# Small input columns projected together with z, in two blocks of 260 columns

**Trace summary.** The page is one execution under the profiler, slowest core; times in us unless marked ns, Lnnn a source line. Parts: engine busy times, 40 slices in busy tenths (PEclk is TensorE's granted clock), DMA queues, the critical chain, the costliest instruction groups (busy, mean ns, idle before and its releaser), DMA issues.

```text
span 3029.4 us, 38393 instructions
## 1 busy us (share of the span) xinstructions
PE 2350.1 (78%) x12552; PEld 1126.6 (37%) x12552; DVE 2182.9 (72%) x5443; ACT 1458.1 (48%) x4171; POOL 1244.5 (41%) x1168
## 2 busy tenths in 40 slices
PE   8998778767886788868786777867786677778887
PEld 4446344224432344324342344323332233223332
DVE  1464777678877878678877888778876778666664
ACT  3432454445665555435655555444543544444443
POOL 0000444444444444444444444444444455544442
PEclk9999899888998899989998989989898888889999
DMA  3431999999999999999999999999999999999998
GB/s 124 149 118 54 404 419 412 421 416 402 400 420 421 413 408 401 419 420 407 402 411 421 418 414 413 419 420 400 410 412 421 406 417 418 403 394 421 422 421 354
DMA packets 192325, 1154.57 MB, mean 381 GB/s; under 512 B 20736, under 2 KB 48000, under 8 KB 60544
## 3 DMA queue, kind: packets, MB, share of 16 engines
q0 software_dynamic: 147456, 1073.81, 85.8%
q1 hardware_dynamic: 30208, 56.32, 5.2%
q10 hardware_dynamic: 14464, 22.02, 2.0%
HBM read 1136.35 MB, written 15.73 MB: 380 GB/s over the span
## 4 chain that ended last, share of the span: by engine, by line
DMA 38%; PE 29%; DVE 12%; ACT 6%; issue 4%; POOL 3%; ACTq 0%; DVEq 0%; SPq 0%; another core or an unknown queue 0%; POOLq 0%
DMA ring_mem<-in_experts,work 37%; PE bank L1725 12%; DVE ring_mem L1413 6%; PE bank L1661 4%; POOL ring_mem L759 3%; PE bank L1446 3%; PE bank L1615 3%; PE bank L1709 2%; ACT work L1047 1%; ACT L1043 1%; ACT L934 1%; ACT work L1043 1%; PE bank L1593 1%; PE bank L1457 1%; ACT L988 1%
## 5 line engine op out<-in xcount | busy, mean ns | idle before, releaser
L759 POOL DMA_INDIRECT ring_mem<-in_experts,work x1024 | 1177.5, 1150 | 1465.6 <-PE bank L1726 1134.9
L1413 DVE CUSTOM_DVE_ANT_0 ring_mem<-ring_mem,work 128x1024 f32<-128x1024 f32 x1024 | 1250.9, 1222 | 524.7 <-DMA ring_mem<-in_experts,work 512.9
L1725 PE MATMUL bank<-ring_mem,work 64*64 64x512 f32 x3584 | 1023.7, 693 | 362.3 <-ACT work L1047 355.8
L1726 PE MATMUL bank<-ring_mem,work 64*64 64x512 f32 x3584 | 1023.9, 693 | 0.0
L1043 ACT ACTIVATE work<-work 128x1 f32<-128x1 f32 x1024 | 206.1, 201 | 1206.6 <-DVE work L1413 1157.7
L1725 PEld LDWEIGHTS bank<-ring_mem,work 64*64 64x64 f32 x3584 | 252.7, 148 | 875.1 <-ACT work L1047 511.5
L1047 ACT ACTIVATE work<-work 128x64 f32<-128x64 f32 (+1 forms) x1024 | 363.9, 355 | 33.6 <-ACT work L1043 0.3
L1035 ACT ACTIVATE work<-kept,work 128x64 f32<-128x64 f32 x896 | 298.3, 333 | 11.0 <-issue 11.0
L1446 PE MATMUL bank<-work 128*128 128x128 f32 x1080 | 188.1, 314 | 135.3 <-ACT work L879 60.0
L1709 PE MATMUL bank<-ring_mem,work 128*128 128x512 f32 x512 | 247.0, 618 | 46.6 <-ACT work L1047 46.0
L1726 PEld LDWEIGHTS bank<-ring_mem,work 64*64 64x64 f32 x3584 | 252.7, 148 | 0.0
(11 more groups left out here) (301 smaller groups left out, 2470.5 us busy)
## 6 DMA issues: line engine op xcount, KB each, us to landing
ring_mem<-in_experts,work POOLq DMA_INDIRECT x1024
work<-in_wc ACTq DMA_DIRECT2D x31, 512.0 KB
ring_mem<-in_w_query SPq DMA_DIRECT2D x16, 576.0 KB, 7.9
late<-in_wc SPq DMA_DIRECT2D x16, 512.0 KB, 3.8
work<-kept_tiles SPq DMA_DIRECT2D x42, 128.0 KB
x_all<-in_w_out SPq DMA_DIRECT2D x1, 4096.0 KB, 18.9
work<-in_x SPq DMA_DIRECT2D x8, 512.0 KB, 11.9
out<-work SPq DMA_DIRECT2D x7, 512.0 KB, 8.9
```

What stands on the lines that cost most here:

```text
L759: G.indirect_dma_start(ring[k % RING], None, a["experts"], bass.IndirectOffsetOnAxis(ap=pick_now[:, k:k + 1], axis=0)).then_inc(got[k % RI ...
L1413: V.tensor_tensor_reduce(out=row, in0=row, in1=hf_tile[t % 2], scale=1.0, scalar=0.0, op0=ALU.mult, op1=ALU.add, accum_out=dots[:, k:k + 1 ...
L1725: PE.matmul(low_sum[half][high if odd else low], of[low], row[low], start=(q == 1 and odd == 1), stop=(q == PICKS - 1))
L1726: m = PE.matmul(high_sum[half][low if odd else high], of[high], row[high], start=(q == 1 and odd == 1), stop=(q == PICKS - 1))
```

**Old kernel.**

| what | value |
|---|---|
| median of 3 runs | 3031.39 us (3022.71 to 3035.57) |
| profiled execution, its own time | 3031.54 us |
| profiled execution, span | 3029.4 us |
| mean granted TensorE clock | 0.912 |
| PE busy in 30 to 40 us of the span | 9.91 us of 10, granted clock 1.00 |
| PE busy over the span | 78% |
| DMA in the chain that ended last | 38% |

**Reference program.**

```python
hn = rms_norm(h, norm_mix_gain[layer])                      # (1, 1024, 1024)
proj = jnp.einsum('bsd,dc->bsc', hn, w_in[layer])           # 512 + 3*512 + 512 + 4 + 4 columns
p_in, q_raw, k_raw, v_raw, z, b_raw, a_raw = jnp.split(proj, SPLIT_POINTS, axis=-1)
...
gdn_out = gated_deltanet_mixer(q_raw, k_raw, v_raw, z, b_raw, a_raw, ...)
h = h + jnp.einsum('bsc,cd->bsd', mixed, w_out[layer])
h = h + peer_ffn(rms_norm(h, norm_ffn_gain[layer]), ...)    # 1024 tokens x 128 gathered experts
return rms_norm(h, norm_final_gain)
```

**Patch.** The weights of z and of the small columns lie in DRAM as one array: for each of eight blocks of the inner dimension, 256 columns of z, the 4 of b, the other 256 of z, the 4 of a. Each block is multiplied in two halves of 260 columns, into banks 2 and 3, the halves alternating. ScalarE empties each bank with one instruction of 256 columns and one of 4. One load replaces two.

```diff
+ZW = 2 * P + 4
...
-        wz, wab, gain_mix, hn, junk = early(DB * HALF), early(DB * 8), early(DM), early(DM), early(DM)
+        wz, gain_mix, hn, junk = early(DB * 2 * ZW), early(DM), early(DM), early(DM)
...
                 sp.dma_start(wz, a["wz"]).then_inc(wz_in, 16)
-                sp.dma_start(wab, a["wab"]).then_inc(wz_in, 16)
...
                     act.wait_ge(z_made, t + 1)
                     act.sem_inc(scalar_steps, 1)
-                    A.activation(z_all[:, ds(t * HALF, HALF)], bank[2], ACT.Copy)
-                    A.activation(ab_all[:, ds(t * 8, 8)], bank[3][:, 0:8], ACT.Copy).then_inc(z_kept, 1)
+                    for b in range(2):
+                        A.activation(z_all[:, ds(t * HALF + b * 2 * P, 2 * P)], bank[2 + b][:, 0:2 * P], ACT.Copy)
+                        m = A.activation(ab_all[:, ds(t * 8 + b * 4, 4)], bank[2 + b][:, 2 * P:ZW], ACT.Copy)
+                    m.then_inc(z_kept, 1)
...
                     for d in range(DB):
-                        PE.matmul(bank[2], hn_tile[s][:, d * P:(d + 1) * P], wz[:, d * HALF:(d + 1) * HALF],
-                                  start=(d == 0), stop=(d == DB - 1))
-                    for d in range(DB):
-                        m = PE.matmul(bank[3][:, 0:8], hn_tile[s][:, d * P:(d + 1) * P], wab[:, d * 8:(d + 1) * 8],
-                                      start=(d == 0), stop=(d == DB - 1))
+                        for b in range(2):
+                            m = PE.matmul(bank[2 + b][:, 0:ZW], hn_tile[s][:, d * P:(d + 1) * P], wz[:, (2 * d + b) * ZW:(2 * d + b + 1) * ZW],
+                                          start=(d == 0), stop=(d == DB - 1))
                     m.then_inc(z_made, 1)
...
-                pe.wait_ge(wz_in, 32)
+                pe.wait_ge(wz_in, 16)
...
-        "wz": rows(w_in[:, n_mixed:n_mixed + HALF]),
-        "wab": rows(w_in[:, n_mixed + HALF:]),
+        "wz": rows(w_in[:, n_mixed + np.concatenate([np.arange(2 * P), HALF + np.arange(4), 2 * P + np.arange(2 * P), HALF + 4 + np.arange(4)])]),
```

**Estimate beforehand.** TensorE was taken to limit the first stage: 1.5 us saved less 0.25 us for evictions, 1.25 us a tile over seven tiles, 8.75 us, less 0.25 us for the last eviction: 8.5 us, so 3023 us, range 3012 to 3034.

**Effect.** About level: a run takes 0.38% less time than it did.

The changed kernel takes 3018.01 us (median of 6 runs, 3015.45 to 3020.63), against 3029.43 us for the kernel before (6 runs, 3022.71 to 3035.57). The ratio is 0.9962, 95% interval 0.9949 to 0.9974: 11.4 us less, 0.4%. The profiled spans are 3029.4 and 3017.5 us.

A forecast was written before the change was run, and what follows sets the result against it.

The forecast's parts named there:

- two terms for the evictions: First stage, ScalarE: about 0.25 us a tile put back by four instructions, and 0.25 us once at the end.
- The main cause: First stage, TensorE: the 16 passes with 8 columns, 1.85 us a tile although they move almost nothing, are removed.
- The saving in the passes: First stage, TensorE: 32 passes of 260 columns should take 7.1 to 7.5 us, saving 1.3 to 1.7, taken as 1.5.
- The evictions: First stage, ScalarE: two more instructions at about 0.17 us each, less overlap, put about 0.25 us a tile back.
- The last eviction: End of the first stage: nothing hides it, so 0.25 us is taken once off the 8.75 us of seven tiles.
- That the first tile gains nothing: After tile 0, TensorE waits 0.85 us for the normed third tile; ending earlier only lengthens that wait.
- The end of the first stage: The eight token tiles of norm, transpose and z projection were said to end before 90 us of 3029 us.
- Everything behind it should shift forward by that much: Behind the first stage: the next stage starts 8.5 us earlier and the expert gather keeps its length.
- The clock: Long stage: denser matmuls or shifted gather lower the granted clock, losing 1% of 3000 us, giving 3050; slower by over 0.5%: 0.07.

**Why the prediction came out as it did.**

The prediction was 3023 us, 8.5 us less than before; measured were 11.4 us less (3029.43 to 3018.01 us). Direction, stage and main cause were right. The sum was too small: its two terms for the evictions took off 2.0 us, where 0.9 us was measured over seven tiles, and what the clock and the first tile added was not in it.

- **The main cause** is that the sixteen passes with 8 columns are gone. They took 1.85 us a tile. With fourteen of the sixteen left out of the old kernel, and nothing else changed in it, a tile's period fell from 9.80 to 8.24 us, 0.11 us a pass, and the kernel took 3017.95 us. With z split over two banks but the narrow passes kept it took 3029.02 us, with the new weight layout and the old passes 3029.55 us: neither of these is the gain. Each narrow pass has its own weight load, and the loads are busy for the whole of a microsecond of narrow passes, but only 0.86 of 2 us under the 512-column passes. So the loads are read as what sets the pace; no run changed a load by itself. The Trainium skill, TensorE: Matmul & The Clock Gate, section "LDWEIGHTS (loading the stationary operand)", says that a weight load's time goes by its columns alone, their number divided by 1.2 in ns; for 128 columns that is 107 ns, an estimate. The 0.11 us a pass agree with it, as a pace: the record of a single load lasts 0.19 us.
- **The saving in the passes** was put at 1.5 us a tile, from passes of 256 columns in a later stage (16 in 3.73 us). It measured 1.55 us (8.80 to 7.25 us).
- **The evictions**: emptying the banks with four ScalarE instructions instead of two was expected to give back 0.25 us a tile; that term was mis-sized. From the last z pass to the next tile's first it measured 0.13 us more (1.01 to 1.14 us): the two more instructions are small (0.17 and 0.19 us) and overlap, and a half of z is emptied in 0.38 or 0.39 us, the whole in 0.60 us. Net 1.41 us a tile instead of 1.25 us, 1.1 us over seven tiles.
- **The last eviction** was taken off once more, 0.25 us. That was double: the last tile gains 1.41 us like the others, with its eviction in it.
- **That the first tile gains nothing**, because it waits for the rest of x, held in the first pair of traces (second tile at 26.91 and 27.00 us). In a second pair the old kernel's first tile ran at half pace for so long that it held up the second itself, at 27.36 us, and the change gained 0.35 us there.
- **The end of the first stage** was put before 90 us. The old kernel's last z passes end at 96.06 us. The sum goes by the number of tiles, so this did not enter it.
- **"Everything behind it should shift forward by that much"** held in these two pairs of traces: from the first gather of experts to the end it is 2727.0 or 2727.1 us in all four. It is no rule: in the changed kernel with the old passes put back in the seventh tile the next stage started 4.78 us later, and the one run still took 3017.89 us, because from the first gather to the end it was 2719.8 us. Between the stage's end and the first gather another 0.6 us went (11.40 and 11.97 us in one pair, 10.22 and 10.90 us in the other): in the stage between, the granted clock falls to 0.50 in both kernels, but at different work, and costs the old kernel more.
- **The clock** was foreseen as a loss only, in the long stage. There it stayed (0.90 from 310 to 3015 us in both kernels). In the first stage it fell to 0.50 in the old kernel's profiled execution, for 1.69 us more in its last tile. That is part of the 11.9 us between the two spans, but not a sure part of the change: in a second execution of the same kernel the fall was absent, and the spans were 10.9 us apart.

Not settled is how often the old kernel pays for that fall, and so whether the median gain is nearer to 10.9 or to 11.9 us; the interval of the gain, 0.26% to 0.51%, holds both.

**What to carry to other kernels.**

In this kernel a matmul pass with 8 columns cost 0.11 us, with the weight load busy all the time; under wide passes the loads were hidden. Where a narrow block shares its stationary operand (the one that the weight load brings in) with a wide one, put its columns into the wide one's passes, if need be in two halves, as the 520 columns here; passes of 256 columns cost per column what passes of 512 columns do (7.14 us for 32, 7.10 us for 16). A front stage of 3% of the span is worth its own accounting when all that follows waits for it: in both pairs of traces what was gained there was still there at the end. Judge such a change by the stage itself as well, since the stretch behind it varied by 7 us from trace to trace.

**What the runs showed of the hardware.**

The granted clock of TensorE fell to 0.50 within the first stage in some executions and not in others, each time behind a wait of 0.9 to 3.1 us, and cost 1.6 to 1.7 us a time. Waits of 0.93, 1.13 and 1.75 us passed without a fall in other executions. It went with the first tile: that tile's z passes also run at half pace at first, although the granted clock reads 1.00 there. In the kernel before their weight loads start 0.85 us apart, up to 17.7 us in one trace and up to 19.7 us in the other, and 0.43 us apart from then on. Time that the first tile took beyond a later tile's, and later falls, worked out from the timelines:

| kernel traced | first tile over a later one, us | later falls, us |
|---|---|---|
| before | 8.16 - 7.11 = 1.05 | 1.69 |
| before, second trace | 9.20 - 7.11 = 2.09 | none |
| after with the old passes, new weight layout kept | 7.97 - 7.10 = 0.87 | 1.63 |
| after with z in two halves, narrow passes kept | 8.29 - 7.14 = 1.15 | 1.56 |
| before with two of the sixteen narrow passes | 9.13 - 7.10 = 2.03 | none |
| after with the old passes in the seventh tile | 7.70 - 7.25 = 0.45 | 1.65 (1.16 in the z passes, 0.49 in the transposes ahead of them) and 1.69 |
| after | 9.21 - 7.25 = 1.96 | none |
| after, second trace | 9.10 - 7.25 = 1.85 | none |

The four that were slow longest at first had no later fall in this stage, the other four had. That is an observation on eight traces; what makes the one or the other was not tried. It matters for reading: a slow first tile is mostly hidden behind the arrival of x, a later fall delays the next stage in full.
